# Second pointwise projection with rounded parts, the layer norm's square sums with squares stationary, and a transposed router

## What was changed

The second projection multiplies rounded parts in three float32r matmuls. ACT writes the weights' high parts during the first projection, POOL the low parts, in buffers that are free at that time; POOL also takes over adding the projection's bias to x from DVE. The silu is evaluated twice, once into the rounded high part and once in float32, and DVE subtracts for the low part. A ring buffer of the second projection's weights is released when its low parts are written, not when PE has used it. The dense layer's first high parts wait for the second projection's use of the buffers that they share. The sum of squares has the squares as the stationary operand and the ones as the moving one, so that it comes out with tokens on partitions; the root is POOL's power of one column per tile, spread again over columns by a diagonal matrix and one matmul per tile. The router's logits come out with experts on partitions, are copied by ACT and transposed by PE, and the choice handles the two tiles in alternation.

```diff
+
+        mix_high = [wh[:, k, :] for k in range(SPLITS)] + [hnl[:, 0, :], hnl[:, 1, :], yh[:, :], yl[:, :]]
+        mix_low = [wl[:, k, :] for k in range(SPLITS)] + [q.rearrange("p (c k) s -> p c (k s)", c=2)[:, c, :]
+                                                          for q in (qh, ql) for c in range(2)]
...
-        ln_std = R1[:, 1024:1280]
-        ln_rstd = R1[:, 1280:1536]
+        ln_diag = R1[:, 1024:1280].rearrange("p (t c) -> p t c", t=TT)
...
+                    if U_PW2 <= n - RING < U_FFD:
+                        sp.wait_ge(mix_low_ready, 2 * (n - RING - U_PW2 + 1))
+                    elif n - RING < U_FFD:
                         sp.wait_ge(units_used, n - RING + 1)
                     else:
                         split_done(sp, n - RING, 1)
...
+            pool.wait_ge(pw2b_in, 16)
+            pool.wait_ge(xT_done, 4)
+            for t in range(TT):
+                pool.tensor_tensor(X[:, t, :], X[:, t, :], pw2_bias, ALU.add).then_inc(x_biased, 1)
+
+            for k in range(DC):
+                pool.wait_ge(mix_high_ready, k + 1)
+                pool.tensor_tensor(mix_low[k], ring_half(U_PW2 + k // 2, k % 2), mix_high[k].bitcast(F32),
+                                   ALU.subtract).then_inc(mix_low_ready, 1)
+
+            for t in range(TT):
+                pool.wait_ge(ln_var_ready, t + 1)
+                pool.tensor_tensor(ln_root[:, t:t + 1], ln_var[:, t:t + 1], mhalf[:, t:t + 1],
+                                   ALU.pow).then_inc(ln_root_ready, 1)
             for t in range(TT):
                 root(1, t)
...
-            pool.wait_ge(hnl_ready, TT)
+            pool.wait_ge(hnl_ready, TT + 1)
...
+                if c in (3, 5):
+
+                    for k in range(2 * c - 6, 2 * c - 2):
+                        if k % 2 == 0:
+                            landed(sa, U_PW2 + k // 2)
+                        sa.copy(mix_high[k], ring_half(U_PW2 + k // 2, k % 2)).then_inc(mix_high_ready, 1)
...
-            sa.activation(warm[:, 0:1], eps[:, 0:1], ACT.Sqrt).then_inc(tables, 1)
+            sa.activation(warm[:, 0:1], eps[:, 0:1], ACT.Silu).then_inc(tables, 1)
             for t in range(TT):
                 for part, (lo, hi) in enumerate(((0, DVE_CHUNKS), (DVE_CHUNKS, DC))):
                     sa.wait_ge(vc_ready, 2 * t + part + 1)
                     sa.activation(tokens(sq[:, lo:hi, :], t), tokens(vA if part == 0 else vB, t),
                                   ACT.Square).then_inc(sq_ready, 1)
             for t in range(TT):
-                sa.wait_ge(var_done, t + 1)
-                sa.activation(ln_std[:, t * P:(t + 1) * P], PB[3 - t][:, 0:P], ACT.Sqrt,
-                              bias=eps[:, 0:1]).then_inc(std_ready, 1)
-
-            sa.activation(warm[:, 1:2], eps[:, 0:1], ACT.Silu).then_inc(tables, 1)
-            for t in range(TT):
                 for c in range(DC):
 
                     sa.wait_ge(vn_ready, 2 * t + (1 if c < DVE_CHUNKS else 2))
-                    sa.activation(tokens(sq[:, c, :], t), tokens(v_chunk(c), t), ACT.Silu,
-                                  bias=cv[:, CV_LNB + c:CV_LNB + c + 1],
-                                  scale=cv[:, CV_LNG + c:CV_LNG + c + 1]).then_inc(s_ready, 1)
+                    norm = dict(bias=cv[:, CV_LNB + c:CV_LNB + c + 1], scale=cv[:, CV_LNG + c:CV_LNG + c + 1])
+                    sa.activation(tokens(hTh[:, c, :], t), tokens(v_chunk(c), t), ACT.Silu, **norm).then_inc(s_high, 1)
+                    sa.activation(tokens(sq[:, c, :], t), tokens(v_chunk(c), t), ACT.Silu, **norm).then_inc(s_ready, 1)
...
 
                         sa.wait_ge(halves_used, later * PASS_HALVES + (half_no(n, h) - SPLITS + 1))
+                    elif h == 0:
+
+                        sa.wait_ge(units_used, U_PW2 + half_no(n, h) // 2 + 1)
...
             token_high(0)
+            sa.wait_ge(by_expert_done, 1)
+            sa.copy(by_expert[:, 0, :], PB[0][0:E, 0:P]).then_inc(by_expert_out, 1)
+            token_high(1)
+            sa.wait_ge(by_expert_done, 2)
+            sa.copy(by_expert[:, 1, :], PB[1][0:E, 0:P]).then_inc(by_expert_out, 1)
             high_parts(expert_at["g", 0, 1])
-            token_high(1)
             sa.wait_ge(dgap, 1)
...
+            def ln_row(t):
+
+                pe.wait_ge(ln_diag_ready, t + 1)
+                pe.matmul(PB[5 + t][:, 0:P], ones[:, :], ln_diag[:, t, :], start=True, stop=True).then_inc(ln_row_done, 1)
+
+            keep_busy(1, 8)
             for t in range(TT):
                 for c in range(DC):
+                    if t == 1 and c == 6:
+                        ln_row(0)
                     pe.wait_ge(sq_ready, 2 * t + (1 if c < DVE_CHUNKS else 2))
-                    mm = pe.matmul(PB[3 - t][:, 0:P], ones[:, :], tokens(sq[:, c, :], t), start=(c == 0),
+                    mm = pe.matmul(PB[3 - t][:, 0:P], tokens(sq[:, c, :], t), ones[:, :], start=(c == 0),
                                    stop=(c == DC - 1))
                 mm.then_inc(var_done, 1)
-            keep_busy(1, 10)
+            keep_busy(1, 2)
 
             for t in range(TT):
                 for k in range(DC):
                     if t == 1 and k == 4:
                         raw_T(1, 0, xT_first)
-                    if t == 0 and k % 2 == 0:
-                        landed(pe, U_PW2 + k // 2)
-                    pe.wait_ge(s_ready, DC * t + k + 1)
-                    w = slot(U_PW2 + k // 2).rearrange("p (k f) -> p k f", k=2)
-                    for half in range(2):
-                        mm = pe.matmul(x_bank(t, half)[:, :], tokens(sq[:, k, :], t),
-                                       w[:, k % 2, half * HALF:(half + 1) * HALF], start=(k == 0),
-                                       stop=(k == DC - 1))
+                    if t == 0 and k == 1:
+                        ln_row(1)
+                    if t == 0:
+                        pe.wait_ge(mix_low_ready, k + 1)
+                    pe.wait_ge(s_high, DC * t + k + 1)
+                    for a, w in ((hTh, mix_high[k]), (hTh, mix_low[k]), (hTl, mix_high[k])):
+                        if a is hTl:
+                            pe.wait_ge(s_low, DC * t + k + 1)
+                        for half in range(2):
+                            mm = pe.matmul(x_bank(t, half)[:, :], tokens(a[:, k, :], t),
+                                           w[:, half * HALF:(half + 1) * HALF],
+                                           start=(k == 0 and a is hTh and w is mix_high[k]),
+                                           stop=(k == DC - 1 and a is hTl))
...
+            def logits(t):
+
+                pe.wait_ge(by_expert_out, t + 1)
+                pe.transpose(PB[2 + t][:, 0:E], by_expert[:, t, :], ident[0:E, 0:E]).then_inc(logits_done, 1)
+
             for t in range(TT):
                 pe.wait_ge(hrT_act, t + 1)
                 pe.wait_ge(hrT_dve, t + 1)
                 for k in range(DC):
-                    mm = pe.matmul(PB[t][:, 0:E], hrT[:, k, t * P:(t + 1) * P], rw[:, k, :],
+                    mm = pe.matmul(PB[t][0:E, 0:P], rw[:, k, :], hrT[:, k, t * P:(t + 1) * P],
                                    start=(k == 0), stop=(k == DC - 1))
-                mm.then_inc(logits_done, 1)
-            keep_busy(3, 11)
+                mm.then_inc(by_expert_done, 1)
+            keep_busy(3, 2)
+            logits(0)
+            logits(1)
+            keep_busy(0, 8)
 
             pe.wait_ge(mask_ready, 1)
             pe.wait_ge(consts, 10)
-            pe.matmul(PB[2][:, 0:E], tri, mask[:, 0, :], start=True, stop=True)
-            pe.matmul(PB[2][:, E:2 * E], tri, mask[:, 1, :], start=True, stop=False)
-            pe.matmul(PB[2][:, E:2 * E], ones[:, :], mask[:, 0, :], start=False, stop=True).then_inc(rank_done, 1)
+            pe.matmul(PB[1][:, 0:E], tri, mask[:, 0, :], start=True, stop=True)
+            pe.matmul(PB[1][:, E:2 * E], tri, mask[:, 1, :], start=True, stop=False)
+            pe.matmul(PB[1][:, E:2 * E], ones[:, :], mask[:, 0, :], start=False, stop=True).then_inc(rank_done, 1)
...
                 for half in range(2):
+                    pe.wait_ge(hnl_ready, TT + half)
                     for t in range(TT):
...
-            ve.wait_ge(pw2b_in, 16)
-            ve.wait_ge(xT_done, 4)
-            for t in range(TT):
-                ve.tensor_tensor(X[:, t, :], X[:, t, :], pw2_bias, ALU.add).then_inc(x_biased, 1)
...
-                ve.wait_ge(std_ready, t + 1)
-                link(ve.reciprocal(tokens(ln_rstd, t), tokens(ln_std, t)))
-                r = tokens(ln_rstd, t).rearrange("p (a s) -> p a s", a=1)
+            def ln_variance(t):
+
+                ve.wait_ge(var_done, t + 1)
+                ve.tensor_scalar(ln_var[:, t:t + 1], PB[3 - t][:, 0:1], EPS, None, ALU.add).then_inc(ln_var_ready, 1)
+
+            def ln_scale_diag(t):
+
+                ve.wait_ge(ln_root_ready, t + 1)
```

(110 more changed lines are left out.)

## The program it belongs to

```python
def conformer_conv_module(h, pw1_w, pw1_b, dw_w, dw_b, ln_g, ln_b, pw2_w, pw2_b):
    u = h @ pw1_w + pw1_b
    a, gate = jnp.split(u, 2, axis=-1)
    u = a * jax.nn.sigmoid(gate)
    u = depthwise_conv(u, dw_w, width=31) + dw_b
    u = jax.nn.silu(layernorm(u, ln_g, ln_b))   # (u - mu) * rsqrt(var + 1e-6) * g + b
    return u @ pw2_w + pw2_b                    # 256 x 1024 by 1024 x 1024, added to x

# in moe_swiglu
logits = t @ router_w + router_b                # 256 x 1024 by 1024 x 8
top_v, top_i = lax.top_k(logits, 2)
gates = jax.nn.softmax(top_v, axis=-1)
```

## Where the time went without the edit

| what | value |
|---|---|
| time, median of 3 runs | 1395.81 us (1395.0 to 1400.91) |
| profiled execution: own time / span | 1393.66 us / 1391.9 us |
| busy share PE / DVE / ACT / POOL | 98% / 85% / 71% / 7% |
| 60 to 102 us (taps, mean): PE / DVE / ACT / POOL busy | 42.00 / 40.09 / 24.83 / 0.00 us |
| 102 to 110.6 us (layer norm): PE / DVE / ACT / POOL busy | 8.42 / 6.18 / 6.12 / 0.00 us |
| 110.6 to 142 us (second projection): PE / DVE / ACT / POOL busy | 30.19 / 11.54 / 14.21 / 0.57 us |
| 405 to 422 us (router): PE / DVE / ACT / POOL busy, clock | 16.55 / 11.60 / 9.26 / 9.05 us, 0.90 |
| TensorE clock granted, whole execution | 0.997 |

### One profiled run, no edit

The page is one execution under the profiler, slowest core; times in us unless marked ns, Lnnn a source line. Parts: engine busy times, 40 slices in busy tenths (PEclk is TensorE's granted clock), DMA queues, the critical chain, the costliest instruction groups (busy, mean ns, idle before and its releaser), DMA issues.

```text
span 1391.9 us, 20466 instructions
## 1 busy us (share of the span) xinstructions
PE 1370.0 (98%) x6699; PEld 1136.2 (82%) x6699; DVE 1178.7 (85%) x1391; ACT 985.6 (71%) x1249; POOL 93.3 (7%) x121
## 2 busy tenths in 40 slices
PE   9999999999999999999999999999999999999997
PEld 8885888888887888888888888888888888888885
DVE  3993666667768998999999899999989999999997
ACT  3174544455667788877878887787888788778885
POOL 1000000002224000000000000000000000000000
PEclk9999999999999999999999999999999999999999
DMA  9602665555637999999999999999999999999992
GB/s 293 228 24 79 205 195 187 186 198 166 197 103 289 395 396 367 395 395 374 359 394 395 337 394 394 354 376 394 393 332 394 396 353 379 395 384 342 395 394 104
DMA packets 197230, 428.97 MB, mean 308 GB/s; under 512 B 7263, under 2 KB 44255, under 8 KB 197182
## 3 DMA queue, kind: packets, MB, share of 16 engines
q1 hardware_dynamic: 192510, 412.79, 81.0%
q0 software_dynamic: 4512, 15.51, 4.0%
q10 hardware_dynamic: 160, 0.04, 0.0%
HBM read 419.67 MB, written 8.65 MB: 308 GB/s over the span
## 4 chain that ended last, share of the span: by engine, by line
PE 91%; DVE 4%; ACT 3%; issue 1%; ACTq 0%; DVEq 0%; POOL 0%; POOLq 0%
PE bank L1135 70%; PE bank L1184 6%; PE bank L1075 4%; PE bank L1186 3%; PE bank L1095 2%; PE bank L1120 2%; PE bank L1424 2%; DVE wl L1611 2%; ACT wh L773 1%; PE bank L1001 1%; ACT prob L853 0%; ACT both L916 0%; PE bank L1106 0%; PE bank L1332 0%; PE bank L1085 0%
## 5 line engine op out<-in xcount | busy, mean ns | idle before, releaser
L1611 DVE TENSOR_TENSOR wl<-ring,wh 128x1024 fp32r<-128x1024 f32 x758 | 907.9, 1224 | 70.7 <-ACT wh L773 25.7
L773 ACT CAST wh<-ring 128x1024 fp32r<-128x1024 f32 x758 | 789.3, 1055 | 167.5 <-PE bank L1135 167.5
L1135 PE MATMUL bank<-wh,both 128*128 128x512 f32 (+1 forms) x1888 | 583.5, 391 | 0.9 <-DVE wl L1611 0.7
L1135 PEld LDWEIGHTS bank<-wh,both 128*128 128x128 f32 x1888 | 349.0, 188 | 72.3 <-DVE wl L1611 2.8
L1135 PE MATMUL bank<-wl,both 128*128 128x512 f32 (+1 forms) x944 | 366.4, 388 | 0.0
L1135 PEld LDWEIGHTS bank<-wl,both 128*128 128x128 f32 x944 | 177.2, 188 | 37.1
L1135 PE MATMUL bank<-wh,ath 128*128 128x512 f32 x512 | 201.2, 393 | 0.9
L1135 PE MATMUL bank<-wl,ath 128*128 128x512 f32 x512 | 199.6, 390 | 0.0
L1135 PE MATMUL bank<-wh,atl 128*128 128x512 f32 x512 | 199.3, 389 | 0.0
L1184 PE MATMUL bank<-both,wh 128*128 128x512 f32 x352 | 124.8, 399 | 1.4 <-DVE both L1640 1.1
L1135 PEld LDWEIGHTS bank<-wh,ath 128*128 128x128 f32 x512 | 96.1, 188 | 23.5 <-DVE wl L1611 3.8
(11 more groups left out here) (251 smaller groups left out, 892.0 us busy)
## 6 DMA issues: line engine op xcount, KB each, us to landing
ring<-in_moe_w_gate SPq DMA_DIRECT2D x112, 1024.0 KB, 7.4
ring<-in_moe_w_up SPq DMA_DIRECT2D x112, 1024.0 KB, 7.7
ring<-in_moe_w_down SPq DMA_DIRECT2D x112, 1024.0 KB, 7.8
ring<-in_conv_pw_w SPq DMA_DIRECT2D x12, 1024.0 KB, 10.9
ring<-in_ffd_w_gate SPq DMA_DIRECT2D x11, 1024.0 KB, 5.3
ring<-in_ffd_w_up SPq DMA_DIRECT2D x11, 1024.0 KB, 5.5
ring<-in_ffd_w_down SPq DMA_DIRECT2D x11, 1024.0 KB, 5.0
ring<-in_w_q SPq DMA_DIRECT2D x4, 1024.0 KB, 4.9
```

The costliest lines, as they stand in the source:

```text
L773: sa.copy(wh[:, place(n, h), :], ring_half(n, h)).then_inc(wh_ready, 1)
L1135: mm = pe.matmul(out_bank, lhs, rhs, start=start and n == 0, stop=stop and n == 2, **kw)
L1611: ve.tensor_tensor(wl[:, place(n, h), :], ring_half(n, h), wh[:, place(n, h), :].bitcast(F32), ALU.subtract).then_inc(wl_ready, 1)
```

## Expected

PE and the chain of waits through it were taken to set the pace, savings reaching the kernel's end whole. Sum: -5.5 -1.5 +0.3 +0.8 -1.0 = -6.9 us, so 1388.9 us, range 1385.5 to 1392.6.

## On the chip

Change in run time: +0.55%.

The changed kernel takes 1403.6 us (median of 9 runs, 1402.99 to 1405.76) where the one before takes 1395.81 (9 runs). The ratio is 1.0055, with a 95% interval of 1.0039 to 1.0071: slower by half a per cent, where half a per cent faster was forecast. The profiled execution spans 1401.7 us against 1391.9.

What follows compares the result with a forecast made beforehand.

Steps and rivals of the forecast that it cites:

- the preparation of weights costs nothing: First projection: POOL's subtractions, some 24 us out of 80, and ACT's casts fit idle time; size nothing.
- The rival: Convolution: POOL's subtractions slow DVE's taps by a sixth; with late weight parts 9 us, 1398 us; slower given 0.06.
- Second projection in rounded parts: Second projection: 96 rounded matmuls at 0.231 us, 22.2 us in place of 27.7, so 5.5 us less.
- row matmul: Inside the second projection: one added for the new layer norm, giving back 0.3 us.
- Layer norm: Between variance and first matmul: Silu table load of 1.28 us leaves the chain, root takes more hops; 1.5 us less.
- Behind the projection: After the second projection: late high parts of dense weights make the last addition to x wait for DVE 0.8 us longer.
- Router: Router: fewer idle matmuls and interleaved tiles bring the ranks about 1 us sooner.

## Looking back

### Why the prediction was wrong

**The main cause of the outcome.** While GpSimd (POOL) reads SBUF, a VectorE (DVE) instruction with two inputs in SBUF waits for the whole GpSimd instruction, and the convolution's taps are such instructions: a tap beside a subtraction took 2.5 us in place of 0.4. The eight subtractions that write the weights' low parts, 2.4 us each, put the end of the convolution and of the mean from 102.37 to 119.10 us, 16.7 us. The rest of the change gained 7.4 us, which leaves the loss. With the subtractions cut to one column each the whole change took 1386.36 us against 1393.76 for the kernel before in the same series. With nothing but eight such subtractions added, the kernel before took 1410.12 us, 16.4 more. Sixteen writes of zeros in their place, 14.4 us of POOL's work, changed nothing (1394.21). So the cause is shown from both sides.

**The step that failed: "the preparation of weights costs nothing".** The prediction put this term at nothing, and the runs show 16.7 us in its place. It was argued from POOL's idle time and ACT's idle time, and both are right: ACT's casts cost nothing, and POOL was done at 74.8 us. But the time of a GpSimd instruction is not only GpSimd's. DVE was busy 40.09 of the 42 us from 60 to 102 us, with almost nothing to give. Eight of its instructions took 1.8 to 2.6 us in place of 0.4 to 0.5, which puts off the gated inputs of the last two chunks of channels from 69.11 to 86.00 us, and PE's taps wait for them. Neither engine can make this up: DVE has 76 more taps to do, 30.2 us, and PE 30 us of taps and sums. DVE's last tap ends at 116.96 us, against 101.20 in the kernel with one-column subtractions: 15.8 us. Some 0.8 us more lies between this tap and the end of the mean (2.14 us in place of 1.31), and PE's clock fits it: after its second wait, from 79.42 to 86.63 us, the granted clock was 0.50 until 90 us and 0.91 until 94.

The Trainium skill states this on the page "SBUF — State Buffer", section "Who interferes with whom": a DVE instruction with two SBUF inputs contends with a GpSimd instruction that reads SBUF and not with one that only writes, and one of them is blocked fully. The traces agree on each point: 2.5 us per tap beside reading subtractions of 2.5 us, 0.40 beside writes, and 0.86 for a pair of gating instructions, whose first input is in PSUM, as without POOL. The same section has the blocked side wait until the other's instruction is finished; here the trace goes further, and a subtraction waited from 44.49 to about 55.3 us, through some 28 taps in unbroken sequence.

**The rival was named, but mis-sized and thought unlikely.** The prediction did give POOL's subtractions slowing DVE's taps as the way to the other side, at 9 us and 1398 us in all, and a slower kernel 6 chances in 100. It took the slowdown as a share, a sixth. It is no share: once POOL is in, DVE loses about 2.0 us for each subtraction of 2.4 us, 15.8 us for eight. The rival's 9 us stand against 16.7. The 6 in 100 stood for a kernel slower by more than half a per cent, over 1402.8 us, which the rival's own 1398 does not reach.

The numbers of the kernel before could not carry "costs nothing": DVE was full in exactly the stage where POOL had 0.00 us busy, so no row showed the two engines reading SBUF side by side there. The price of 2.4 us per 1024 columns came from a stretch in which DVE read from PSUM. But the same trace held a sign, among POOL's groups in the expert passes:

```profile
L650 POOL TENSOR_TENSOR row_seen<-spare_row 128x1 f32<-128x1 f32 x7 | 7.9, 1135 | 306.0 <-DVE row_next L1856 306.0
L646 POOL TENSOR_TENSOR row_seen<-spare_row 128x1 f32<-128x1 f32 x7 | 6.9, 984 | 67.8 <-DMA sum_rows<-R,row_now 52.7 <-issue 15.1
L656 POOL TENSOR_TENSOR row_seen<-spare_row 128x1 f32<-128x1 f32 x7 | 2.2, 318 | 415.3 <-ACT R L967 415.3
```

All three add one column to another. With DVE idle beside it the addition took 0.32 us (at 545.55). At 483.10, just behind the start of DVE's weight subtractions, which have two inputs in SBUF and take 1.22 us each, it took 1.14 us, and at 446.07 2.69 us, until DVE went on to an instruction with one input in PSUM. That shows GpSimd waiting for DVE; what DVE pays when it is the one to wait, no row of the kernel before shows.

**Bias additions moved off DVE.** Not counted as a gain in the sum, rightly: POOL needs 4.71 us for what DVE did in 2.36, DVE's next two taps wait for it (3.81 us in place of 0.74), and the long run of taps starts 1.04 us later. The end of the mean hardly feels it: with the additions on POOL and the subtractions cut to one column it is at 102.51 us, 0.14 later than before.

**Second projection in rounded parts: right.** Forecast 5.5 less, and 0.3 given back for a row matmul. It ran from 126.08 to 149.3 us, 23.2 in place of 28.6, so 5.4 less. Matmul counts times a duration taken from an equal stage held.

**Layer norm: right.** From the mean to the projection's first matmul it is 6.98 us in place of 8.26, 1.3 less; forecast 1.5. The table load now stands ahead of the squares, where nobody waits for it.

**Behind the projection: right in kind.** Its last addition to x does wait for DVE, but only some 0.2 us; forecast 0.8.

**Router: right.** 0.9 us less between the first dense and the first expert matmul, forecast 1.0, because the idle matmuls no longer outlast the choice. The choice itself comes no sooner: it was ready 272.0 us after the first dense matmul and is now ready 272.4 us after it, so the interleaved tiles and the transposed logits together saved nothing that shows there.

Together the terms that were summed gave -6.9; measured they are -5.4 - 1.3 + 0.2 - 0.9 = -7.4, and the kernel without the subtractions lies 7.4 us under the one before (5.3 to 10.0 by the interval of the ratio); its dense product starts at 136.09 us, where 136.4 was forecast. By the traces the sum was good to half a microsecond. It lacked one term of +16.7, the end of the convolution; 0.4 us more came up during the expert passes (970.6 us from their first matmul to the end in place of 970.2) and was not looked into. 16.7 - 7.4 + 0.4 = 9.7 us, and the profiled spans differ by 9.8.

### What to carry to other kernels

Before work is given to an idle GpSimd, look at what VectorE runs at that time: if VectorE is full and its instructions take two inputs from SBUF, each GpSimd instruction that reads SBUF is paid for mostly by VectorE (here 2.0 us for each 2.4 us), and GpSimd takes about twice as long for the same subtraction (2.4 against 1.22 us). Give it work that only writes, or put it beside VectorE instructions with an input in PSUM or beside idle time, and let the critical engine have the work itself if neither exists. Cutting the GpSimd instructions shorter makes each wait shorter and the waits more numerous, and brings little.

### What the runs showed of the hardware that was not expected

- A long run of two-input taps was not broken by a waiting GpSimd. In the kernel with subtractions of one column each, the first of them, a matter of 0.19 us, took 10.8 us, until DVE came to a tap with one SBUF input. In the changed kernel the first subtraction lasted 13.16 us. Once GpSimd is in, they take turns one for one, and why it is not kept out again was not settled. Nor is it kept out of every unbroken run: in the kernel before, a one-column addition that came 0.14 us behind the start of three weight subtractions on DVE (at 483.10 us) was done when the first of them was.

The instructions by tile in the kernel with one-column subtractions (ns min/median/max):

```profile
L589 POOL TENSOR_TENSOR wl<-ring,wh x4: 186/1155/10834, 44.7 to 57.7; 128x1 fp32r<-128x1 f32 x4
```

- A tap with a single SBUF input (TENSOR_SCALAR, 128 x 256 float32) is shut out as well: 2.4 us beside a subtraction, 0.43 without. The page "VectorE: DVE Perf Modes" of the Trainium skill says in "Mode 2×_2P" that such an instruction may fetch one tensor through both read ports; that would fit, and no run here tells it from another reason.
- PE's wait has an echo in its clock. PE had nothing to do from 67.6 to 70.1 us, and in the stretches after it the granted clock is 0.53, 0.50 and 0.57, near the lower of the two levels, 1.2 GHz. This fall cost nothing, since PE then waited for DVE a second time. The one behind that second wait did cost PE: its next 116 taps took 27.30 us, and at the pace of the kernel before (140 in 30.39 us) they take 25.2. Most of these 2.1 us were hidden behind DVE's own taps. The busy times by stretch in the changed kernel (PE, PEld, DVE, ACT, POOL, PEclk, DMA share, GB/s):

```profile
67.60:70.10 2.50, 0.00 (x0) 0.00 (x0) 2.50 (x3) 0.00 (x0) 2.50 (x2) 1.00 0.69 199
70.10:72.40 2.30, 1.37 (x3) 1.17 (x4) 2.30 (x3) 1.01 (x3) 2.30 (x2) 0.53 1.09 369
72.40:74.90 2.50, 2.50 (x7) 1.99 (x6) 2.50 (x2) 1.15 (x4) 2.39 (x1) 0.50 1.12 361
74.90:77.40 2.50, 2.50 (x8) 1.95 (x8) 2.50 (x8) 1.22 (x4) 0.00 (x0) 0.57 1.00 394
```
